# Scatters in two parts, clearing in the query phase, and the samples' sums in four column groups

**Profiler page.** How to read it: one execution, slowest core, us unless ns; L and a number is a source line. 1 busy time by engine, 2 the same in 40 slices (tenths; PEclk the granted TensorE clock), 3 DMA queues, 4 the chain that set the end, 5 groups by cost and what they waited for, 6 DMA issues and landing times.

```text
span 2520.7 us, 32894 instructions
## 1 busy us (share of the span) xinstructions
PE 2229.5 (88%) x12425; PEld 1903.2 (76%) x12425; DVE 1502.9 (60%) x3037; ACT 840.4 (33%) x1145; POOL 1062.8 (42%) x588
## 2 busy tenths in 40 slices
PE   6999999869888799999993019999999999999998
PEld 4998899747668788888782018888888888888886
DVE  4766677554736588877971018566465555555552
ACT  3434445551242232333341004334332222323221
POOL 1332245055513108777777761000264444444441
PEclk8999999978999899999997559999999999999999
DMA  7221221747456957776674238666664555545540
GB/s 262 68 84 55 70 70 58 223 139 223 143 190 165 308 151 142 151 148 137 124 161 84 0 71 255 183 168 182 205 267 184 197 200 200 198 186 199 193 157 34
DMA packets 324688, 392.81 MB, mean 156 GB/s; under 512 B 52305, under 2 KB 262629, under 8 KB 324290
## 3 DMA queue, kind: packets, MB, share of 16 engines
q1 hardware_dynamic: 225474, 319.64, 40.5%
q10 hardware_dynamic: 58768, 58.76, 6.9%
q0 software_dynamic: 40320, 12.73, 5.1%
HBM read 305.70 MB, written 81.39 MB: 154 GB/s over the span
## 4 chain that ended last, share of the span: by engine, by line
PE 41%; POOL 16%; issue 4%; DMA 3%; DVE 1%; ACT 0%; DVEq 0%; SPq 0%; ACTq 0%; POOLq 0%
PE bank L2713 28%; POOL gates_scattered_dram L2347 16%; PE bank L2166 11%; DMA gates_scattered_dram<-sel 2%; PE bank L2664 2%; PE bank L2669 1%; DMA area<-gates_dram 0%; DMA gates_dram<-area 0%; DMA work<-sample_rows_dram 0%; DVE harea L2156 0%; DVE area L2504 0%; DVE work L2563 0%; PE bank L2733 0%; DVE harea L2142 0%; ACT harea L2149 0%
## 5 line engine op out<-in xcount | busy, mean ns | idle before, releaser
L2166 PE MATMUL bank<-pH,harea 128*128 128x512 f32 x2048 | 649.7, 394 | 2.3 <-DVE harea L2156 2.3
L2347 POOL DMA_INDIRECT gates_scattered_dram<-sel x256 | 423.5, 1654 | 231.7 <-DVE sel L2405 105.4
L2166 PEld LDWEIGHTS bank<-pH,harea 128*128 128x128 f32 x2048 | 387.2, 189 | 82.4 <-DVE harea L2156 3.1
L2166 PE MATMUL bank<-pL,harea 128*128 128x512 f32 x1024 | 400.6, 391 | 0.0
L2713 PE MATMUL bank<-area,work 128*128 128x512 f32 x1536 | 350.8, 389 | 0.0
L2713 PEld LDWEIGHTS bank<-area,work 128*128 128x128 f32 x1536 | 288.3, 188 | 59.9
L2713 PE MATMUL bank<-harea,pH 128*128 128x512 f32 x1024 | 315.9, 390 | 0.0
L2340 POOL TENSOR_TENSOR work<-work,work 128x1024 fp32r<-128x1024 f32 x64 | 155.7, 2434 | 345.6 <-ACT work L2588 345.6
L2156 DVE TENSOR_TENSOR harea<-harea,harea 128x1024 fp32r<-128x1024 f32 x128 | 156.6, 1224 | 161.3 <-PE bank L2166 160.0
L864 PE MATMUL ps_in<-hH_in,wH_in 128*128 128x260 f32 x816 | 237.4, 291 | 2.7 <-DVE projarea L915 1.4
L2340 POOL TENSOR_TENSOR pL<-work,pH 128x1024 fp32r<-128x1024 f32 x64 | 155.1, 2424 | 195.1 <-ACT pH L2588 195.1
(11 more groups left out here) (539 smaller groups left out, 3644.3 us busy)
## 6 DMA issues: line engine op xcount, KB each, us to landing
harea<-in_peer_u_dram SPq DMA_DIRECT2D x256, 256.0 KB, 4.8
work<-in_peer_v_dram SPq DMA_DIRECT2D x64, 1024.0 KB, 4.9
hidden_dram<-harea ACTq DMA_DIRECT2D x64, 512.0 KB, 2.7
wb_in<-in_w_in_dram SPq DMA_DIRECT2D x26, 1024.0 KB, 5.0
wstage<-in_w_ada_dram SPq DMA_DIRECT2D x32, 512.0 KB, 5.1
gates_scattered_dram<-work SPq DMA_DIRECT2D x32, 512.0 KB
gates_dram<-area ACTq DMA_DIRECT2D x8, 2048.0 KB, 9.1
area<-hidden_dram SPq DMA_DIRECT2D x16, 1024.0 KB, 6.8
```

The lines of the kernel that those rows point to most:

```text
L2166: mm = self.nc.tensor.matmul(self.pa[u % 2][:, :], w[:, k, :], x[:, k, :], start=(n == 0), stop=(n == 3 * KD - 1))
L2347: pool.indirect_dma_start(out=cells, out_offset=bass.IndirectOffsetOnAxis(ap=address_of[i][:, n:n + 1], axis=0), in_=gate_of[i][:, n:n + 1 ...
```

**Old kernel.**

- time, median of 3 (lowest to highest): 2515.91 us (2515.22 to 2521.51)
- the profiled execution's own time: 2522.47 us
- its span in the profile: 2520.7 us
- busy: PE, PEld, DVE, ACT, POOL: 88%, 76%, 60%, 33%, 42%
- the chain that ended last: PE, POOL, issue, DMA: 41%, 16%, 4%, 3%

**Computes.**

```python
qry = einsum('td,de->te', xb, w_query).reshape(-1, PEER_HEADS, 2, D_KEY // 2)
s = einsum('thjd,jkd->thjk', qry, keys)
s_top, i_top = top_k(s, 16)                      # 16 of 128 keys in both halves
cand = s_top[:, :, 0, :, None] + s_top[:, :, 1, None, :]
best, pos = top_k(cand, 16)                      # 16 of the pairs: the experts
idx = take_along_axis(cand_idx, pos)
gates = softmax(best)
act = gelu(einsum('thkd,td->thk', peer_u[idx], xb))
out = einsum('thk,thkd->td', gates * act, peer_v[idx])
```

**Patch.**

- The 32 clears are issued by GpSimd during the query phase, four at its start and two behind each low part of the weights, instead of by SyncE at its end. The end of the query phase no longer waits for them; the first scatter and the first one-hot rows do. VectorE's clearing of the source tile moves to the start of the phase, and the turning of the first expert rows from behind list 7 to behind the last list.
- The scatters keep their order. The first 11 heads' worth (176) are issued ahead of the units' work, 16 more one by one at units 83 to 98, and the last 64 at unit 99. The samples' gathers come between.
- The samples' weighted sums have the value rows as moving side, two columns of weights as stationary side, in four column groups (`mix`): 16 products of 512 columns. ScalarE moves the rows out of PSUM, and 8 products with a choosing matrix turn them to columns.

```diff
@@ -1794,17 +1794,12 @@
                             for g in range(4):
                                 sp.dma_start(dst[32 * a:32 * a + 32, g::4, :].bitcast(F32),
                                              src[32 * g:32 * g + 32, 2 * a:2 * a + 2, 0:T].bitcast(F32)).then_inc(q["shuffled"], 16)
-                    sp.wait_ge(q["s_low"], 1)
-                    sp.wait_ge(q["s_turned"], 1)
-                    for a in range(4):
-                        sp.dma_start(S.hu[0][32 * a:32 * a + 32, :, :], S.uv[a, :, 0:8, :]).then_inc(q["first_in"], 16)
-            sp.wait_ge(q["zeroed"], 1)
-            for g in range(NG):
-                sp.dma_start(scattered[g].rearrange("i (c b) e -> i c (b e)", c=ZPARTS),
-                             bcast(zero, 1, ZPARTS)).then_inc(q["zero_out"], 16)
+            sp.wait_ge(q["s_low"], 1)
+            sp.wait_ge(q["s_turned"], 1)
+            for a in range(4):
+                sp.dma_start(S.hu[0][32 * a:32 * a + 32, :, :], S.uv[a, :, 0:8, :]).then_inc(q["first_in"], 16)
             sp.wait_ge(q["shuffled"], 16 * 32)
             sp.wait_ge(q["s_out"], 16)
-            sp.wait_ge(q["zero_out"], 16 * NG)
 
         @block.gpsimd
         def _(pool):
...
@@ -1812,8 +1807,16 @@
                 pool.wait_ge(q["high"], n + 1)
                 nc.gpsimd.tensor_tensor(wL[n % 2], raw(n), wH[n % 2].bitcast(F32), ALU.subtract).then_inc(q["low"], 1)
 
+            def clear(g):
+                pool.dma_start(scattered[g].rearrange("i (c b) e -> i c (b e)", c=ZPARTS), bcast(zero, 1, ZPARTS)).then_inc(S.cleared, 16)
+
+            pool.wait_ge(q["zeroed"], 1)
+            for g in range(4):
+                clear(g)
             for n in range(2, CHUNKS):
                 move_low(n)
+                clear(2 * n)
+                clear(2 * n + 1)
 
         @block.scalar
         def _(act):
...
@@ -1932,6 +1935,7 @@
         def _(dve):
             own = Chain(dve, q["dve_own"])
             V = nc.vector
+            V.memset(zero, 0.0).then_inc(q["zeroed"], 1)
             V.tensor_tensor(sq[:, :, :], x_s, x_s, ALU.mult).then_inc(q["s_sq"], 1)
 
             def scale(k):
...
@@ -1971,11 +1975,10 @@
                 if k == 5:
                     dve.wait_ge(q["s_high"], 1)
                     V.tensor_tensor(XL[:, :, T:N], sample, XH[:, :, T:N].bitcast(F32), ALU.subtract).then_inc(q["s_low"], 1)
-            V.memset(zero, 0.0).then_inc(q["zeroed"], 1)
             for n in range(CHUNKS - LATE):
                 dve.wait_ge(q["kept"], n + 1)
                 best_of_list(V, own, S.lists[n], S.wk, S.top[:, :, n, :], S.idx[:, :, n, :], range(NC))
-                if n == 7:
+                if n == CHUNKS - LATE - 1:
                     dve.wait_ge(q["first_in"], 64)
                     for u in range(2):
                         V.transpose(S.ut[:, u].rearrange("p k (b r) -> p b k r", b=4),
...
@@ -2213,6 +2216,7 @@
     TURN = {u + 1: i - SC for u, (i, s) in STEP.items() if s == STEPS - 1 and i >= SC}
     NQUADS = (NC - SC) * L // 4
     PER_BLOCK = TB // 4
+    EARLY_HEADS = 11
     with Phase(nc) as ctx:
         sem = ctx.sem
         banks = ctx.enter_context(nc.psum_tensor("bank", [P, 8, 512], F32))
...
@@ -2233,7 +2237,8 @@
         stage = [carve(sc, 4096 * i, (P, NG, JG, TB)) for i in range(2)]
         rows = [carve(work, D * i, (P, D)) for i in range(4)]
         us, xs = rows[0:2], rows[2:4]
-        ef, dot, act_s, w_s = (ctx.enter_context(nc.sbuf_tensor(f"{n}_sm2", [P, B], F32)) for n in ("ef", "dot", "act", "w"))
+        ef, dot, act_s, to_token = (ctx.enter_context(nc.sbuf_tensor(f"{n}_sm2", [P, B], F32)) for n in ("ef", "dot", "act", "to_token"))
+        w_s = ctx.enter_context(nc.sbuf_tensor("w_sm2", [P, B // 2, 4], F32))
         eu = ctx.enter_context(nc.sbuf_tensor("eu_sm2", [P, B], U32))
         ts = ctx.enter_context(nc.sbuf_tensor("t_sm2", [P, KD, B], F32))
         r_s = ctx.enter_context(nc.sbuf_tensor("r_sm2", [P, B], F32))
...
@@ -2295,6 +2300,7 @@
                         sp.dma_start(rt[:, :, h * TOPK:(h + 1) * TOPK], rs[h * B:(h + 1) * B, :, :]).then_inc(m["s_moved"], 16)
                 if p == 59:
                     sp.wait_ge(m["mixed_s"], B)
+                    sp.wait_ge(m["mixed_t"], 1)
                     load_v(0, 0, 0, 0)
                     load_v(0, 0, 0, 1)
 
...
@@ -2339,17 +2345,20 @@
                 pool.wait_ge(v_high, 2 * JG * i + (2 * JG * o + JG * s + j + 1))
                 nc.gpsimd.tensor_tensor(vL[s][:, j, :], vs[j // 2][:, j % 2, :], vH[s][:, j, :].bitcast(F32), ALU.subtract).then_inc(v_low, 1)
 
-            def scatter(i, h):
-                pool.wait_ge(located, PH // 2 * i + h // 2 + 1)
-                if h:
-                    pool.wait_ge(spread[i], 16 * TOPK * h)
-                for n in range(h * TOPK, (h + 1) * TOPK):
-                    pool.indirect_dma_start(out=cells, out_offset=bass.IndirectOffsetOnAxis(ap=address_of[i][:, n:n + 1], axis=0),
-                                            in_=gate_of[i][:, n:n + 1], in_offset=None, compute_op=ALU.add).then_inc(spread[i], 16)
-
-            for i in range(SC):
-                for h in range(PH):
-                    scatter(i, h)
+            def scatter(n):
+                i, n = divmod(n, P)
+                h = n // TOPK
+                if n == 0 and i == 0:
+                    pool.wait_ge(S.cleared, 16 * NG)
+                if n % TOPK == 0:
+                    pool.wait_ge(located, PH // 2 * i + h // 2 + 1)
+                    if h:
+                        pool.wait_ge(spread[i], 16 * TOPK * h)
+                pool.indirect_dma_start(out=cells, out_offset=bass.IndirectOffsetOnAxis(ap=address_of[i][:, n:n + 1], axis=0),
+                                        in_=gate_of[i][:, n:n + 1], in_offset=None, compute_op=ALU.add).then_inc(spread[i], 16)
+
+            for n in range(EARLY_HEADS * TOPK):
+                scatter(n)
             for u in range(UNITS):
                 if u == 80:
                     pool.wait_ge(m["numbered"], 1)
...
@@ -2365,6 +2374,11 @@
                     pool.wait_ge(m["mixed_s"], 4)
                     for b in range(4, B):
                         gather_v(b)
+                if 83 <= u < 83 + TOPK:
+                    scatter(EARLY_HEADS * TOPK + u - 83)
+                if u == 83 + TOPK:
+                    for n in range((EARLY_HEADS + 1) * TOPK, SC * P):
+                        scatter(n)
                 if TAIL <= u < TAIL + JG:
                     value_low(0, 0, 0, u - TAIL)
             for j in range(JG):
...
@@ -2391,6 +2405,7 @@
                     dve.wait_ge(m["multiplied"], q - OH + 1)
                 if q == 0:
                     dve.wait_ge(kept, 1)
+                    dve.wait_ge(S.cleared, 16 * NG)
                 if q % (L // 4) == 0:
                     dve.wait_ge(m["res_s"], q // (L // 4) + 1)
                 for t in range(4):
...
@@ -2482,9 +2497,13 @@
                                            op0=ALU.mult, op1=ALU.add, accum_out=dot[:, b:b + 1]).then_inc(m["dotted"], 1)
                 if u == 92:
                     dve.wait_ge(m["gelued_s"], 1)
-                    V.tensor_tensor(w_s[:, :], act_s[:, :], S.sel[:, 2, T:N], ALU.mult).then_inc(m["weighed_s"], 1)
+                    V.tensor_copy(to_token[:, :].rearrange("p (m g) -> p m g", m=2), S.ident[:, :].rearrange("p (g r) -> p r g", g=4)[:, 0:2, :])
+                    V.memset(banks[:, 4:6, :], 0.0)
+                    own(V.memset(w_s[:, :, :], 0.0))
+                    V.tensor_tensor(w_s[:, :, 0:4:3], act_s[:, :].rearrange("p (m g) -> p g m", m=2),
+                                    S.sel[:, 2, T:N].rearrange("p (m g) -> p g m", m=2), ALU.mult).then_inc(m["weighed_s"], 1)
                 if u == 106:
-                    dve.wait_ge(m["mixed_s"], B)
+                    dve.wait_ge(m["mixed_t"], 1)
                     V.tensor_copy(S.accs[:, :, :], bank[4][:, 0:KD * B].rearrange("p (k b) -> p k b", b=B)).then_inc(m["accs"], 1)
                 x_s = S.xT[:, :, T:N]
                 if u == 107:
...
@@ -2618,6 +2637,9 @@
                 if u == 91:
                     act.wait_ge(m["dotted"], B)
                     nc.scalar.activation(act_s[:, :], dot[:, :], ACT.Gelu).then_inc(m["gelued_s"], 1)
+                if u == 103:
+                    act.wait_ge(m["mixed_s"], B)
+                    nc.scalar.activation(halves(rows[0]), banks[:, 4:6, :], ACT.Copy).then_inc(m["mixed_rows"], 1)
                 if u == 110:
                     act.wait_ge(e["s_scaled"], 1)
                     ends(nc.scalar.activation(r_s[:, :], r_s[:, :], ACT.Ln))
...
@@ -2664,10 +2686,12 @@
                     mm = nc.tensor.matmul(quad[q % 4][:, t, :], oh[q % OH][:, 1, t, :], oh[q % OH][:, 0, t, :], start=True, stop=True)
                 mm.then_inc(m["multiplied"], 1)
 
-            def sample(b):
-                for k in range(KD):
```

(36 more changed lines are left out.)

**Forecast.** TensorE was taken as bound by GpSimd's program order, 256 scatters ahead of the samples' first gather: -157.8 (idleness) - 7 (clearing) - 7 (sums) + 4 (shared GpSimd and DMA engines) = -168, so 2348 us, range 2334 to 2368.

**Effect.** Faster: a run takes 6.8% less time than it did.

The changed kernel takes 2344.14 us, median of 4 runs (2340.0 to 2356.29), beside 2518.69 us of the kernel before in the same runs: a ratio of 0.9316, 95% interval 0.9278 to 0.9354. The difference of the medians is 174.6 us. The profiled execution spans 2341.0 us, 179.7 us less than that of before.

The account below looks back on a forecast made before the run.

Parts of the forecast that it names:

- 157.8: In the units: with only 176 scatters ahead of the samples' first gather, TensorE's whole idleness of 157.8 us goes.
- 7 less 4: Query phase: earlier clearing takes 7 us of a 12 us gap; clears sharing GpSimd and DMA engines cost some 4.
- 7 against about 9 for the sums: In the units: the new form of the samples' sums, in place of 13.4 us, saves 7 us.
- The first gathers land just in time: Samples' gathers: eleventh head issued by 1326.93 us, idleness began at about 1345.7, so no wait for rows remains.
- some 170 us: Room for the last 64 scatters, about 141 us: 28 units of about 6.2 us before GpSimd's value-stage work.
- The strongest way to the other side: Late scatters hold up samples' gathers or value stage; 80 times 2.2 us return as TensorE idleness, about 2520 us.
- 5 us had been kept for the barriers: Between query phase and next phase: of the 12 us gap, 5 us stay for barriers and 7 go.
- 13.4 us by eight entries of the chain: Samples' sums, old form: cost put at 8 times 1.68 us, 13.4 us.
- 4.6 + 1.7: Samples' sums, new form: 4.6 us for 16 products with four column groups side by side, 1.7 for the last turn.

**Why the prediction was right.**

The prediction said 2348 us, 2334 to 2368. Measured: 2344.14 us, beside 2518.69 before. The main cause of the 174.6 us is that TensorE no longer stands idle for 157.78 us behind a list of scatters that the waiting work didn't need; the split of that list made the units 159.7 us shorter. The prediction had this mechanism and its size right. Its other terms were small. Term by term the gain was forecast somewhat low (157.8 against 159.7 us for the scatters, 7 less 4 against 7.6 for the clearing, 7 against about 9 for the sums), so no term hides the error of another.

1. **TensorE's idleness was GpSimd's program order, and it goes whole.** All 256 indirect scatters stood ahead of the samples' first gather in GpSimd's program; VectorE stood for the rows that GpSimd fetches there, and TensorE for VectorE, 157.78 us. The prediction took off all of it. With the split of the scatters put into the kernel before as the only change, the idleness fell to 3.9 us, the units became 159.7 us shorter, and the time was 2363.54 us, beside 2522.47 before. With 13 heads of scatters ahead in place of 11 (a head is 16 scatters), the gather came 64.9 us later, the idleness was 59.7 us and the time 2403.18 us (one run). So the wait follows the count of scatters in front, about 2 us each. In the trace scatters and gathers start strictly one after another on GpSimd (1.55 us and a 0.30 us gap each in the idle stretch). The Trainium skill, "DMA: Bandwidth & Descriptors", section "SWDGE vs HWDGE vs iDMA", states that all DMAs issued from GpSimd take the software path, for which one queue is allocated. The trace agrees: the profile has one software queue, and moving the clears from SyncE to GpSimd moved their 16.78 MB from q1 to it (the kernel before, then the changed one: packets, MB, share).

```profile
q1 hardware_dynamic: 225474, 319.64, 40.5%
q0 software_dynamic: 40320, 12.73, 5.1%
```

```profile
q1 hardware_dynamic: 216770, 302.86, 41.6%
q0 software_dynamic: 44928, 29.51, 7.0%
```

2. **"The first gathers land just in time" was almost so, in part by luck.** In the changed kernel VectorE waits 2.96 us for the first rows and TensorE 3.7 us in one piece, 4.4 in all, where the prediction's sum held 0. The prediction set the issue of the eleventh head, 1326.93 us, against the start of TensorE's idleness, 1345.7, which looks like 19 us of room. But VectorE stood already from 1337.46 (1499.22 - 161.76), the eleventh head's last scatter ended at 1329.45, and from the first gather's start to VectorE's use of the rows it took 6.2 us in the kernel before. By these rows the room was about 1.5 us, an estimate (1337.46 - 1329.45 - 0.30 - 6.23). In the changed kernel the rows took 10.6 us, 4.3 longer, and so they came 3 us late.

```profile
1326.93 2.52 POOL L2347 DMA_INDIRECT gates_scattered_dram<-sel  x1 [0.30 <-issue]
```

3. **A term was left out: the clock after the idleness.** While TensorE stood, its granted clock was 0.50 of full, the 1.2 GHz level; the first unit after it had its 24 matmuls done in 7.31 us where the later ones took 5.46, and the eight small ones ahead took 2.08 us where 1.05 is usual. That is about 2.9 us (1.85 + 1.03) that goes with the idleness. It brings the split's part from 156.7 us of waits (161.4 to 4.7) to the 159.7 measured. That this lies so near the forecast 157.8 is partly luck: the wait that was left and the clock's share, neither of them in the sum, go opposite ways. From the chain of waits before:

```profile
1503.50 2.08 PE bank L2664 x8
1505.57 7.31 PE bank L2166 x24
...
1513.77 5.46 PE bank L2166 x24
```

4. **The late scatters do not come back as a wait.** The prediction gave the last 64 about 141 us and saw some 170 us for them. They start at about 1425 us, end at 1560.8, and GpSimd stands 39.5 us before the value stage's first work. The strongest way to the other side, that they would hold up the gathers or the value stage, didn't occur. With the split alone, and the samples' sums as before, the room was 12.5 us; the split works there too, but nearer to its other bound.

5. **The query phase's end: 7 less 4 was forecast, 7.6 came.** With the clears under way during the phase, TensorE's wait for the next phase fell from 12.1 to 2.0 us; 5 us had been kept for the barriers, an amount that no trace gave and that was too much. In the phase itself the products of the queries took 2.4 us longer from first to last (124.6 to 127.0 us), against 4 forecast. With the old clearing put back (and with it the earlier turning of the first expert rows), the phase grew from 135.0 to 142.0 us.

6. **The sums: 7 forecast, 7.5 to 10.4 measured.** The old form was put at 13.4 us by eight entries of the chain; its busy time is 14.8. The new one was put at 4.6 + 1.7, with the four column groups side by side; it is 3.8 + 1.9. The 4.6 came from a group of four small products that took 1.16 us up to the end of its last record; where other work follows at once, that work starts 0.81 us after the group's start. With the old sums put back alone, the units grew by 10.4 us; with the clearing as before in both, the same exchange is worth 7.5. That the column groups do run side by side shows in the records: 16 of 592 ns each stand in 1.90 us. At the pace of those small products, 8 records of 128 columns in 0.81 us, the 16 records of 512 columns would take about 6.5 us one after another, an estimate. The Trainium skill, "TensorEngine Tiling (Array Packing)", section "Tiling Modes", states that different tiles can load and multiply in parallel, and the trace agrees: 1.90 us in place of 6.5.

In sum the stages give -159.7 for the scatters, -7.6 for the clearing and about -9 for the sums, -176, where the prediction had -168; the medians differ by 174.6. The smaller two are read from the stages' lengths in the traces. The total times alone do not tell either from nothing: with the clearing or the sums put back, the ratio to the kernel before was 0.9312 (0.9289 to 0.9334) and 0.9332 (0.931 to 0.9354), beside 0.9316 (0.9278 to 0.9354) of the whole change.

**What to carry to other kernels.**

Look for an engine that stands idle in the profile's slices while a slower one runs through a long list, and ask whether the wait needs the list or merely stands behind it in the same program. Here the gathers needed none of the 256 scatters, and to cut the list in two was worth 6% by itself (ratio 0.936). The cut has two bounds that can be read from the trace before: enough has to move behind so that the first gather's rows land before their user, here VectorE, arrives (two heads too many cost 59 us), and what moves behind has to end before the next stage wants it (39.5 us were left). Take the time from issue to landing into the first bound, and leave room in it: here it was 6.2 us while the other engines stood still and 10.6 while they worked. Parts worth 7 to 10 us in 2344 show in marks inside a trace when total times can't tell them apart; several traces with and without the part say how far to trust the size (here 3 us apart for the sums).

**What the runs showed of the hardware.**

- **The clock at the idleness.** In the kernel before, the mean granted clock was 0.50 from 1360 to 1440 us, with no TensorE work. In the changed kernel it is 1.00 there. The windows, first of before, then of the changed kernel (us, then busy us and count of PE, PEld, DVE, ACT, POOL; granted clock, DMA share, GB/s):

```profile
1360.00:1440.00 80.00, 0.00 (x0) 0.00 (x0) 0.00 (x0) 0.00 (x0) 62.04 (x42) 0.50 0.20 0
```

```profile
1360.00:1440.00 80.00, 80.00 (x417) 66.96 (x416) 60.13 (x148) 33.47 (x39) 44.30 (x31) 1.00 0.94 256
```

- **The samples' rows land later beside full transfers.** From the first gather's start to VectorE's use of its rows it took 10.6 us in the changed kernel, with a DMA share of 0.90 from 1280 to 1360 us, and 5.9 and 6.2 us with 13 heads ahead and in the kernel before, where the units stood still. The last to land was each time not the gather but the copy of 512 KB that GpSimd issues right behind it. That the share of the DMA engines is the reason was not tried.
- **Clears from GpSimd are cheap to issue.** One of 512 KB held GpSimd for 0.68 to 1.10 us, median 0.81, and landed in 3.0 to 10.3 us, median 5.6. Two of them fit into the 4.2 us that GpSimd stood between most low parts in the kernel before.

```profile
L1811 POOL DMA_DIRECT2D gates_scattered_dram<-work x32: 677/812/1097, 718.0 to 837.3; - x32
...
DMA to landing us min/median/max: 3.0/5.6/10.3
```
